# Interleaving attention steps with the u and g projections, with the g norm's root on ScalarE and the transposes after the first norm in groups of four tiles

### What does this kernel compute?

```python
mod   = silu(c) @ w_ada + b_ada                  # 6 x 2048: shift, scale, gate (twice)
h     = x * (1 + scale_mix) + shift_mix          # same for 256 context tokens -> k_ctx, v_ctx
q, k, v, u, g = split(h @ w_in)                  # 1024, 256, 256, 1024, 1024 columns
q, k  = axial_rope(q), axial_rope(k)
attn  = softmax(window of 384 keys + 256 context keys + sink) @ v      # 8 heads, 2 kv heads
g     = layer_norm(gelu(g)) * ln_g + ln_b
gm    = gelu(u) * (w_s[h] @ g[chunk of 128] + b_s)                     # 8 heads
x1    = layer_norm(ALPHA * x + gate_mix * (concat(attn, gm) @ w_out))
ff    = relu((x1 * (1 + scale_mlp) + shift_mlp) @ w_ff1) ** 2 @ w_ff2
out   = layer_norm(ALPHA * x1 + gate_mlp * ff)
```

### Which lines change?

The two first tiles of q are projected before the attention steps, between the transposes of k, and their first use no longer waits on the context tiles. Q gets a buffer per head and tile (`QT[h][t]`) instead of one per head, and k its own rotation buffers (`KR`). In `at_step` the scores move ahead of the transposes of q and of the denominators (`at_den`), and a w_ada group or its second stage stands in the middle of the step, in the main bank that the step does not use. The five attention steps without a main group now have the first five groups of g. For g's norm, 12 small VectorE instructions (an inverse root by iteration) become one addition, a `Sqrt` on ScalarE and a reciprocal, and the root, the normalisation and the mixing come one tile later. After the first norm, the transposes are made for four tiles at once, so that one instruction evacuates 128x512 instead of 128x128. One w_ada group moves from g to the output projection.

```diff
-        QT = [mk("QT%d" % h, "B", h * 2048, BF16, [TOK]) for h in range(8)]
+        QT = [[mk("QT%d_%d" % (h, t), "B", h * 2048 + t * 256, BF16, [128]) for t in range(NT)] for h in range(8)]
...
+        Wq0 = wload("win", 0)
+        q_mm(Wq0, 0, PSB[2])
+        kv_tr(6)
+        kv_evac(8)
+        kv_tr(7)
+        kv_evac(9)
+        rope(PSB[2], 0, 4, 1, QR[0])
+        q_mm(Wq0, 1, PSB[3])
+        rope(PSB[3], 0, 4, 2, QR[1])
...
-        def at_step(main, qphase, mid=None, tail=None, tail_act=None):
+        def at_step(main, qphase, mid=None, tail=None, ada=None, idle=None):
...
-            if ok(k - 1):
-                at_den(k - 1)
             if ok(k - 3):
                 at_ot(k - 3)
             if ok(k - 1):
                 at_tr(k - 1, 0, "scalar" if qphase else "vector")
+            if ok(k):
+                at_scores(k)
+            if ok(k - 1):
+                at_den(k - 1)
             if mid is not None:
                 mid()
-            if ok(k):
-                at_scores(k)
-            if main is not None:
-                mm_part(pb.ap, pairs[8:], rds, pb, False, True)
+            if ada is not None:
+                ada_chunk(ada, idle)
+            else:
+                ada_flush(idle)
+            mm_part(pb.ap, pairs[8:], rds, pb, False, True)
...
-        while at_k[0] < NP + 3:
-            at_step(None, False)
...
-            newton_rstd(mv)
+            act(gg.ap[:, half * 512:(half + 1) * 512], pb.ap, AF.Gelu_apprx_tanh, [pb], [gg])
+            vec(lambda e: e.bn_stats(out=st.ap[:, half * 6:(half + 1) * 6], in_=gg.ap[:, half * 512:(half + 1) * 512]), [gg], [st])
+            if half == 1:
+                vec(lambda e: e.bn_aggr(out=mv.ap[:, 0:2], in_=st.ap[:, 0:12]), [st], [mv])
+                vec(lambda e: e.tensor_scalar(out=mv.ap[:, 2:3], in0=mv.ap[:, 1:2], scalar1=EPS, scalar2=None, op0=ALU.add), [mv], [mv])
+
+        def g_rstd(t):
+            mv = MV[t]
+            act(mv.ap[:, 3:4], mv.ap[:, 2:3], AF.Sqrt, [mv], [mv])
+            vec(lambda e: e.reciprocal(out=mv.ap[:, 4:5], in_=mv.ap[:, 3:4]), [mv], [mv])
...
-        for t in range(NT):
-            g_mm(t, 0)
-            ada_flush()
-            if t >= 1:
-                g_z(t - 1)
-            g_mm(t, 1)
-            g_gelu(t)
-            if t >= 1:
-                g_mix(t - 1)
-            if t in g_ada:
-                ada_chunk(g_ada[t])
+        for gi in range(2 * NT):
+            t, half = gi // 2, gi % 2
+            attn = at_k[0] < NP + 3
+            pb = mains[gi % 2] if attn else PSB[gi % 4]
+            pairs = [(HT[k].ap[:, (t + 1) * 128:(t + 2) * 128], Wg[half].ap[:, k, :]) for k in range(16)]
+
+            def g_tail(t=t, half=half, pb=pb):
+                g_gelu(t, half, pb)
+                if half == 0 and t >= 1:
+                    g_rstd(t - 1)
+                if half == 1 and t >= 1:
+                    g_z(t - 1)
+            if attn:
+                at_step((pb, pairs, [Wg[half]] + HT), False, tail=g_tail, idle=mains[(gi + 1) % 2])
+            else:
+                mm_group(pb.ap, pairs, [Wg[half]] + HT, [pb])
+                ada_flush()
+                g_tail()
+            if half == 0 and t >= 2:
+                g_mix(t - 2)
+            if gi in g_ada:
+                ada_chunk(g_ada[gi])
...
-        def ln1_tr(t):
-            zb = ZB[t % 2]
-            for i in range(2):
+        def ln1_trg(tg):
+            for kk in range(8):
                 pt_ = bank()
                 ptb = pt_.ap.bitcast(BF16)
...
+                transposes([(ptb[:, (j * 4 + t) * 128:(j * 4 + t + 1) * 128], ZB[t].ap[:, (2 * kk + j) * 128:(2 * kk + j + 1) * 128]) for j in range(2) for t in range(4)],
+                           ZB, [pt_])
+                for j in range(2):
+                    k = 2 * kk + j
+                    src, dst = ptb[:, j * 512:(j + 1) * 512], H2Tall.ap[:, k, tg * 512:(tg + 1) * 512]
+                    wr = H2T[k][4 * tg:4 * tg + 4]
+                    if kk % 2 == 0:
+                        act(dst, src, AF.Identity, [pt_, A2, B2], wr, bias=B2.ap[:, k:k + 1], scale=A2.ap[:, k:k + 1])
...
-        wo_ada = {(0, 3): 18, (1, 3): 19}
+        wo_ada = {(0, 3): 17, (1, 3): 18, (2, 3): 19}
...
+            if t == 5:
+                ln1_trg(0)
             if t >= 1:
                 ln_rstd(t - 1)
                 ln1_zb(t - 1)
-            if t >= 2:
-                ln1_tr(t - 2)
...
-                            if gi == 0:
-                                ln1_tr(NT - 1)
+                            if gi == 4:
+                                ln1_trg(1)
                             ffn1_group(W1[c], c, m, tg, sq_on_act=True)
```

More of the change, by code:

```diff
@@ L240, in build_program @@
         P.regions["A"].remove(Xall)
-        QT = [mk("QT%d" % h, "B", h * 2048, BF16, [TOK]) for h in range(8)]
+        QT = [[mk("QT%d_%d" % (h, t), "B", h * 2048 + t * 256, BF16, [128]) for t in range(NT)] for h in range(8)]
         QTall = mk("QTall", "B", 0, BF16, [8, TOK]); P.regions["B"].remove(QTall)
-        ZB = [mk("ZB%d" % i, "B", 8192 + i * 4096, BF16, [2048]) for i in range(2)]
         HID = [[mk("HID%d_%d" % (k, g), "B" if k < 8 else "W3", (k % 8) * 2048 + g * 1024, BF16, [512]) for g in range(2)] for k in range(16)]
@@ L264, in build_program @@
         QR = [mk("QR%d" % i, "C", 20480 + i * 1024, BF16, [512]) for i in range(3)]
+        KR = [mk("KR%d" % i, "C", 23552 + i * 512, BF16, [256]) for i in range(3)]
         LN1G = mk("LN1G", "W3", 0, F32, [2048])
@@ L281, in build_program @@
         OB = [dmk("OB%d" % i, BF16, [256]) for i in range(2)]
+        ZB = [mk("ZB%d" % i, "B", 8192 + i * 4096, BF16, [2048]) for i in range(2)] + [mk("ZB%d" % (2 + i), "D", PM[0].lo + i * 4096, BF16, [2048]) for i in range(2)]
+        assert PM[0].lo + 8192 <= OB[1].hi
         GG = [mk("GG0", "A", 53248, F32, [1024]), mk("GG1", "D", PM[0].lo, F32, [1024])]
@@ L304, in build_program @@
         AC = [AC0, AC1]
-        NWT = dmk("NWT", F32, [8])
         TMPW = [mk("TMPW%d" % i, "B", i * 2048, F32, [512]) for i in range(2)]
@@ L394, in build_program, with ada_stage2 @@
         ada_pend = []
-        def ada_stage2(n):
+        def ada_stage2(n, pb2=None):
             chunk, q = n // 4, n % 4
-            pb2 = bank()
+            pb2 = pb2 or bank()
             if chunk in (2, 5):
@@ L420, in ada_stage2, with ada_flush, ada_chunk @@
             vec(fn2, [pb2, BADAT], [mc])
-        def ada_flush():
+        def ada_flush(pb2=None):
             while ada_pend:
-                ada_stage2(ada_pend.pop(0))
-        def ada_chunk(n):
+                ada_stage2(ada_pend.pop(0), pb2)
+        def ada_chunk(n, pb=None):
             W = wload("ada", n)
             lhs = LB if n < 8 else LF
-            pb = bank()
+            pb = pb or bank()
             def fng(te):
@@ L521, in kv_evac @@
             pb = kv_bank[t]
-            rope(pb, 0, 2, t, QR[t % 3])
+            rope(pb, 0, 2, t, KR[t % 3])
             vec(lambda e: e.tensor_copy(out=Vb[t].ap, in_=pb.ap[:, 256:512]), [pb], [Vb[t]])
@@ L527, in kv_tr @@
             ptb = pt_.ap.bitcast(BF16)
-            qr = QR[t % 3]
+            qr = KR[t % 3]
             transposes([(ptb[:, h * 128:(h + 1) * 128], qr.ap[:, h * 128:(h + 1) * 128]) for h in range(2)], [qr], [pt_])
@@ L545, in build_program @@
         kv_mm(9, PSB[1])
-        for k in range(16):
-            act(HCT[k].ap, CTXT.ap[:, k, :], AF.Identity, [CTXT, MODCOL[0], MODCOL[1]], [HCT[k]],
-                bias=MODCOL[0].ap[:, k, 1:2], scale=MODCOL[1].ap[:, k, 1:2])
         kv_tr(4)
@@ L552, in build_program, with q_mm @@
         kv_evac(7)
+        for k in range(16):
+            act(HCT[k].ap, CTXT.ap[:, k, :], AF.Identity, [CTXT, MODCOL[0], MODCOL[1]], [HCT[k]],
+                bias=MODCOL[0].ap[:, k, 1:2], scale=MODCOL[1].ap[:, k, 1:2])
+        def q_mm(W, t, pb):
+            mm_group(pb.ap, [(HT[k].ap[:, (t + 1) * 128:(t + 2) * 128], W.ap[:, k, :]) for k in range(16)], [W] + HT, [pb])
+        Wq0 = wload("win", 0)
[7 more added lines that the diff above has]
+        rope(PSB[3], 0, 4, 2, QR[1])
         def ctx_k(hk, pb):
@@ L560, in ctx_v @@
             act(VC.ap[:, tb, :], pb.ap[:, 0:256], AF.Copy, [pb], [VC])
[L561 to L567, removed]
+        ctx_k(0, PSB[4])
         kv_tr(8)
-        ctx_v(1, PSB[5])
+        ctx_k(1, PSB[5])
         kv_tr(9)
+        ctx_v(0, PSB[6])
+        ctx_v(1, PSB[7])
         wfree(Wkv)
+        for i in range(2):
+            pb = PSB[2 + i]
+            mm_group(pb.ap, [(ONESB.ap, WST.ap[:, 4 * i:4 * i + 4, :].rearrange("p a b -> p (a b)"))], [ONESB, WST], [pb])
+            for hh in range(4):
+                h = 4 * i + hh
+                vec(lambda e, pb=pb, hh=hh, h=h: e.scalar_tensor_tensor(out=BB.ap[:, h * 128:(h + 1) * 128], in0=pb.ap[:, hh * 128:(hh + 1) * 128], scalar=BCOL.ap[:, h:h + 1],
+                    in1=BB.ap[:, h * 128:(h + 1) * 128], op0=ALU.mult, op1=ALU.add), [pb, BCOL, BB], [BB])
```

(79 more changed lines are left out.)

### What does the profiler show before the change?

One profiled execution on the slowest core, in us unless ns is written; L12 is line 12 of the kernel. 1 busy time (PEld: TensorE's weight loads), 2 busy tenths in 40 slices (PEclk: granted clock), 3 DMA queues, 4 the chain that ended last, 5 costly groups with the idle time before them and its releaser, 6 DMA issues.

```text
span 1663.8 us, 20047 instructions; the slowest of 8 cores (1642.9 to 1663.8 us)
## 1 busy us (share of the span) xinstructions
PE 1404.1 (84%) x7430; PEld 675.1 (41%) x7430; DVE 705.9 (42%) x1391; ACT 305.8 (18%) x565; POOL 47.0 (3%) x91
## 2 busy tenths in 40 slices
PE   1244787789877679979999999999999999999993
PEld 1022444445433334434444444444444444444341
DVE  0000355577545565677124422244311333113698
ACT  0111334545431100283210011100011000111000
POOL 1100000000000000000000000000000000000000
PEclk9855899999888889989999999999999999999997
DMA  9999954455553299535882525252525252526412
GB/s 177 189 214 217 193 92 83 83 99 106 102 107 71 51 242 202 107 58 108 147 150 51 101 51 101 52 102 51 102 51 102 51 102 51 102 51 128 97 79 101
DMA packets 21216, 179.94 MB, mean 108 GB/s; under 512 B 3200, under 2 KB 6016, under 8 KB 10112
## 3 DMA queue, kind: packets, MB, share of 16 engines
q0 software_dynamic: 12912, 153.59, 48.9%
q1 hardware_dynamic: 8208, 25.07, 4.6%
HBM read 311.26 MB, written 8.39 MB: 192 GB/s over the span
## 4 chain that ended last, share of the span: by engine, by line
PE 68%; DVE 12%; DMA 11%; issue 6%; ACT 3%; DVEq 0%; another core or an unknown queue 0%; ACTq 0%; POOL 0%; SPq 0%; POOLq 0%
PE psd L335 29%; PE ps L335 28%; PE ps L475 5%; DMA regW<-w_ada 5%; DMA regC<-xT 3%; DMA regC<-w_ff 2%; DVE regD L596 2%; DMA regA<-x_tm 1%; ACT regD L324 1%; DVE regA L875 1%; PE ps L343 1%; DVE regA L809 1%; DVE regA L963 1%; DVE regD L958 1%; PE ps L435 1%
## 5 line engine op out<-in xcount | busy, mean ns | idle before, releaser
L335 PE MATMUL psd<-regC,regW 128*128 128x512 bf16 (+1 forms) x1088 | 237.5, 378 | 5.2 <-ACT regC L324 5.2
L335 PE MATMUL ps<-regC,regW 128*128 128x512 bf16 x1056 | 233.8, 382 | 0.0
L335 PEld LDWEIGHTS psd<-regC,regW 128*128 128x128 bf16 x1088 | 107.0, 99 | 132.7 <-issue 7.9
L335 PEld LDWEIGHTS ps<-regC,regW 128*128 128x128 bf16 x1056 | 103.9, 99 | 126.9 <-issue 4.9
L324 ACT ACTIVATE regD<-ps 128x512 f32<-128x512 f32 (+1 forms) x90 | 56.5, 628 | 522.8 <-PE ps L335 508.7
L947 DVE TENSOR_TENSOR regW<-regD 128x512 bf16<-128x512 f32 x64 | 44.3, 692 | 196.2 <-ACT regD L324 196.2
L335 PE MATMUL ps<-regW 128*128 128x512 bf16 x480 | 113.4, 379 | 0.0
L335 PE MATMUL psd<-regW,regB 128*128 128x512 bf16 x480 | 113.4, 379 | 0.0
L335 PE MATMUL ps<-regW,regB 128*128 128x512 bf16 x480 | 113.4, 379 | 0.0
L335 PE MATMUL psd<-regW 128*128 128x512 bf16 x480 | 113.4, 379 | 0.0
L958 DVE TENSOR_TENSOR regD<-ps,regD 128x512 f32<-128x512 f32 x64 | 44.2, 690 | 109.1 <-PE ps L335 109.1
(11 more groups left out here) (148 smaller groups left out, 1517.6 us busy)
## 6 DMA issues: line engine op xcount, KB each, us to landing
regW<-w_ff POOLq DMA_DIRECT2D x31, 2048.0 KB, 14.0
regW<-w_ada POOLq DMA_DIRECT2D x24, 2048.0 KB, 16.1
regW<-w_in POOLq DMA_DIRECT2D x7, 2048.0 KB, 16.6
regC<-xT POOLq DMA_DIRECT2D x16, 640.0 KB, 44.4
regA<-x_tm SPq DMA_DIRECT2D x8, 1024.0 KB, 24.4
regW<-w_out POOLq DMA_DIRECT2D x4, 2048.0 KB, 21.0
y<-regA SPq DMA_DIRECT2D x7, 1024.0 KB, 3.9
regD<-b_ada SPq DMA_DIRECT2D x8, 256.0 KB, 46.8
```

What stands on the lines that cost most here:

```text
L335: ins = te.matmul(ps_ap, lhsT=l, rhs=r, start=(i == 0), stop=(i == n - 1))
```

### How fast was the old version?

| | |
|---|---|
| measured, median of 3 (lowest to highest) | 1664.29 us (1661.51 to 1668.94) |
| profiled execution: time, span of the slowest core | 1665.34 us, 1663.8 us |
| spans of the eight cores | 1642.9 to 1663.8 us |
| busy: PE, DVE, ACT | 1404.1, 705.9, 305.8 us |
| PE busy in 250 to 270 us (q with attention) | 14.19 us, granted clock 0.94 |
| PE busy in 390 to 410 us (u with attention) | 18.93 us, clock 1.00 |
| PE busy in 450 to 470 us (attention without a main group) | 13.91 us, clock 0.91 |
| PE busy in 510 to 530 us (g) | 11.24 us, clock 0.76 |
| PE busy in 590 to 610 us (output projection begins) | 10.16 us, clock 0.89 |
| PE busy in 730 to 750 us (first norm ends) | 14.10 us, clock 0.74 |
| PE busy in 790 to 1664 us (MLP) | 844.63 of 874 us, clock 0.99 |

### Did it help?

Run time went down by 6.1%.

| | before | after |
|---|---|---|
| undisturbed runs, lowest to highest | 1661.51 to 1668.94 us | 1563.37 to 1564.58 us |
| ratio, 95% interval | 1 | 0.9394, 0.9372 to 0.9416 |
| span of the slowest core in the profile | 1663.8 us | 1561.8 us |
| granted clock of that core | 0.935 | 0.953 |

The ratio makes the kernel 6.1% faster, 101 us of 1664.5 us. Two other runs of the changed kernel, 1590.78 and 1762.52 us, had one die slower at a lower clock and are left out of the ratio.

The account below looks back on a forecast made before the run. Up to the MLP, chains across engines hold TensorE, not its own work. Terms 20 + 5 + 5 + 28 + 12 - 2 = 68 us, 64 us after new waits, give 1600 us, range 1572 to 1632 us.

Parts of the forecast that it names:

- The step of q: Attention steps under q: next scores directly follow the exponentials, 7.2 us a step, so 14 steps give about 20 us.
- the w_ada groups in u: Steps of u, called nearly full: about 5 us gained, mostly where w_ada groups waited for a main bank.
- g: VectorE's chain alone, 10.4 us a tile, falls to some 8 us; with five attention steps filled by its groups, 28 us.
- The strongest counter-case: Mid-step w_ada groups and roots stretch u and g steps by 1 us, q stays 8.7 us: about 1675 us; slower 0.03.
- the load of x: Between g and the norm: the wait of 23.34 us stays and only moves forward.
- The norm and the output projection: Norm's stretch: four-tile evacuations and transposes under the MLP give 12 us; the added w_ada group costs about 2 us.
- the earlier start: Before the attention steps: the earlier start of q gives about 5 us.
- new waits: Whole kernel: some of the 68 us sum will be lost in new waits, leaving 64 us.

### Why the time fell by more than forecast

A main group is the 16 matmuls of a projection onto one bank, and attention work stands between its two halves; a w_ada group is a side group of matmuls for the modulation, with a small second stage one step later that needs VectorE's copy of its result.

**The main cause.** Most of the gain is made in the attention steps under q and u: 53.4 of 102.0 us in the profile (32.2 in q, 21.2 in u). In q it is the order of instructions inside the step. With the old order alone put back, the 14 steps of q went from 92.7 to 120.4 us (124.9 before the change) and the kernel was 34 us slower (29 us by the spans of the profiles). In u it is the place of the w_ada groups. With these groups alone moved to the end of a step, into the bank of its main group (under q as under u), the 16 steps of u went from 96.6 to 125.7 us (117.8 before the change) and the kernel was 42 us slower (35 us by the spans).

**The step of q was read rightly, but only half of its chain.** The forecast had a step of q fall from 8.74 to 7.2 us, since ScalarE's queue reaches the exponentials late, and 14 steps give 20 us. They gave 32.2 us: a step took 8.92 us on average before and 6.62 us after, and one without a w_ada group 6.33 us. The part that the forecast explained did not shrink: from the maxima to the exponentials it was 3.97 us and is now 4.36 us (237.46 to 241.82 us). The other part did, from the exponentials to the next maxima: 4.77 us before, 1.97 us after. The 7.2 us leave some 3 us for it, and that is the estimate that failed. The timeline of the kernel before, in an earlier step of q than the one that the forecast used, shows what was given away:

```profile
257.07 0.42 DVE L611 TENSOR_TENSOR regD<-regD 128x1 f32<-128x1 f32 x2 [1.25 <-ACT regD L324]
...
257.69 0.29 DVE L654 COPY regC<-ps 128x256 bf16<-128x256 bf16 x1
...
258.13 0.38 PE L343 MATMUL ps<-regD,regC 128*128 128x128 bf16 x4 [1.45 <-DVE regC L654]
...
259.36 0.32 PE L587 MATMUL psd<-regA,regB 128*128 128x384 bf16 x1 [0.84 <-ACT regB L324]
...
260.01 0.82 DVE L596 TENSOR_REDUCE regD<-psd 128x1 f32<-128x640 f32 x1 [2.02 <-PE psd L592]
```

VectorE sits 1.25 us until ScalarE is through with the exponentials, because the denominators (L611) are next in its queue. Behind them waits the copy (L654) that frees the bank; for it wait the transposes of q on TensorE (1.45 us); for the copy of their result on ScalarE wait the scores (0.84 us); and only then come the maxima. The scores and the maxima belong to the chain of attention; the denominators, the copy, the transposes and their copy do not, and the change lets them run beside it. The forecast named the denominators and the copy, but it had no row for what they cost and put an estimate of 7.2 us for the new step; the step timed in it was one in which the wait of the scores for ScalarE does not occur. With the denominators alone moved ahead again the steps of q took 8.8 us more, with the full old order 27.7 us (19 to 28 us, by core). It is the pair that hurts: a wait at the head of one in-order queue becomes long only where another engine has work behind it that it could do later.

The rest of the gain in q, 32.2 less 27.7 us, was not tried apart. Two things can make it: the three w_ada groups in q, which at the end of the steps cost 5.7 us in the bank of the main group, and the last step of q, which before the change also held the two matmuls for the bias of g's mixing and took 11.11 us, against 9.35 us with the old order alone put back. Of the 32.2 us, 7.9 us are the same work of TensorE at a higher clock: over the steps of q PE is busy 95.52 us at a clock of 0.95 before, and 87.62 us at 1.00 after.

**The forecast priced the w_ada groups in u at 5 us; they were worth nearly all of the 21.2 us.** The old order alone, with the groups in their new place, cost only 1.8 us in u. The forecast called the steps of u nearly full; the one stretch shown of them, 20 us, has PE busy 18.93 us. Over all 16 steps before the change PE was idle 15.3 of 117.8 us and its clock was 0.94; after it PE is idle 0.3 of 96.6 us and the clock is 1.00. The two rows, before and after, for the steps of u:

```profile
343.60:461.40 117.80, 102.49 (x862) 61.72 (x861) 78.93 (x216) 56.56 (x112) 3.17 (x6) 0.94 0.56 101
```

```profile
304.90:401.50 96.60, 96.30 (x870) 59.91 (x869) 80.19 (x218) 56.93 (x112) 3.17 (x6) 1.00 0.78 132
```

So 15.0 us are idle time and 6.2 us are the same matmuls at the higher clock. The second part was missing from the sum altogether. In the kernel before, the four groups stood behind a step, two of them in the bank of its main group and two in the other bank. Those in the main group's bank and their second stages waited for VectorE's copy of the main group (L744), 7.6 us in all; behind the other two the next main groups waited (L475), 6.0 us. These are the waits of TensorE over the steps of u before the change:

```profile
PE ps L435 <- DVE regA L744: 4.0, 2, 2.3
PE ps L475 <- DVE regD L611: 4.0, 2, 2.0
PE ps L475 <- DVE regD L415: 2.0, 2, 1.0
PE ps L401 <- DVE regA L744: 1.8, 1, 1.8
PE ps L409 <- DVE regA L744: 1.8, 1, 1.8
```

Behind some of them, not all, the half group ran at half the clock:

```profile
417.21 1.25 PE L435 MATMUL ps<-regW,regD 128*32 128x512 bf16 x16 [2.26 <-DVE regA L744]
...
418.39 3.34 PE L475 MATMUL ps<-regA,regW 128*128 128x512 bf16 x8
```

A wait of 2.26 us cost 1.45 us more in the next half group, which takes 1.89 us at the full clock. The Trainium skill, page "TensorE: Matmul & The Clock Gate", section "HAM oscillation — how this bites in real kernels", says that a kernel whose TensorE pauses again and again between short bursts pays for the fall of the clock each time. This trace agrees over the steps as a whole, where the granted clock was 0.94 with the pauses and 1.00 without, but not for each pause: behind the first waits of this stretch, 1.78 us each, the half groups took 1.90 and 1.89 us.

The new place needs both of its parts. With the groups at the end of the step but in the free bank, the kernel was 29 us slower: now the next main group waited, 14.7 us over the steps of u, for VectorE to empty that bank. The 16 steps took 111.3 us so, and 125.7 us with all groups in the main group's bank; the kernel before, with two of each kind, lies between with 117.8 us. In the middle of a step VectorE has half a main group, 1.89 us, and the attention work behind it before anybody wants the bank.

**g gave 34.5 us where 28 were forecast, and that it came so near is in part luck.** The forecast put g on VectorE's chain alone, 10.4 us a tile, and let it fall to 8 us. It fell to 8.71 us. With the iteration put back on VectorE the stretch was 8.3 us longer and the kernel 9 us slower; with the last attention steps run before g, 8.5 us longer and about 11 us slower. The other 18 us of this stretch were not tried apart, but the traces show a term that the forecast did not have. Before the change only four of the seven intervals between tiles were 10.4 to 10.6 us; the three that held the second stage of a w_ada group were 13.4, 19.9 and 20.1 us, 22 us more than 10.4 us each. The second stage of such a group (L409) stood on TensorE ahead of the tile's other main group and waited for VectorE's copy (L441), which stood behind the norm and the mixing; VectorE then waited for the GELU of that main group (L787):

```profile
DVE regD L787 <- ACT regD L324: 19.1, 3, 6.8
...
PE ps L409 <- DVE regD L441: 16.4, 3, 6.9
```

After the change two such groups are left in g, the wait of the second stage is 6.5 us in two, and the longest interval is 12.6 us. So VectorE did not hold g alone.

**The strongest counter-case did not come.** It let the roots on ScalarE and the mid-step groups stretch every step of u and g by 1 us while the steps of q stay at 8.7 us. The steps of u fell from 7.36 to 6.04 us on average. In g the root's round trip holds VectorE for 1.03 us in the tile shown and never longer in this stretch, since ScalarE is otherwise free and VectorE has one other instruction to do. The timeline of the changed kernel:

```profile
437.09 0.15 DVE L768 TENSOR_SCALAR regD<-regD 128x1 f32<-128x1 f32 x1
437.19 0.69 DVE L765 BATCH_NORM_STATS2 regD<-regD 128x6 f32<-128x512 f32 x1
437.32 1.28 ACT L325 ACT_TABLE_LOAD   x1 [0.48 <-DVE regD L768]
...
438.62 0.20 ACT L325 ACTIVATE regD<-regD 128x1 f32<-128x1 f32 x1
...
438.92 0.16 DVE L773 RECIPROCAL regD<-regD 128x1 f32<-128x1 f32 x1 [1.03 <-ACT regD L325]
```

The Trainium skill, page "ScalarE: Activation LUTs", section "What ACT_TABLE_LOAD costs", gives about 1283 ns for the load, and this trace agrees with 1.28 us. It adds a drain of about 1380 ns for each switch; here the root starts 0.02 us after the load ends, so the measurement decides for 1.3 us.

**x, the norm and the MLP.** The forecast that the load of x only moves was right (23.34 and 24.23 us). The norm and the output projection gave 18.1 us against 10 forecast, but 9.7 us of this came back in the MLP, so that 8.5 us stayed. About 6 us of the return are the 64 transposes of the second four tiles, which now stand in the MLP (646.2 to 652.1 us, 2.1 us of it a wait for VectorE). Another 3.3 us are a new wait of TensorE for w_ada: its weights are loaded into the slot that the last output projection frees. Before the change the slow end of the norm covered that load. This is read from the two traces only; the norm was not tried alone.

**Why the range missed.** Of the 38 us between forecast and profile, 12 are the step of q, 16 the w_ada groups in u, 6.5 are g, 1.6 are the earlier start, and 4 were taken off for new waits; against them stand 0.9 us for x and 1.6 us less than forecast behind it. The two large errors go the same way: in q and in u TensorE lost most of its idle time (29.3 to 5.1 us and 15.3 to 0.3 us), and with it 14.1 us at the lower clock that the forecast had not priced. The steps that failed are therefore two terms of the sum: 7.2 us for a step of q, which measured 6.62 us on average, and 5 us for u, which measured 21.2 us.

### What carries over to other kernels?

In a software pipeline over in-order engines, look at what stands ahead of the chain's next instruction in each queue: a small instruction that waits for another engine belongs behind everything that could already run, and work off the chain (here the transposes of q) behind the chain's own. A side group placed inside a pipelined step should take the bank that the step leaves idle, and early enough that the engine that empties it has time before the next user; here the end of the step cost 24 to 29 us in the idle bank and 35 to 42 us in the busy one (by the spans, by the ratios). When pricing a wait of TensorE, count that the next matmuls may run at the lower clock. And a side group's second stage, which needs a copy from another engine, should not stand ahead of a main group that could already run: in g three such places went with 22 us before the change, though this was not tried apart.

### What was not expected of the hardware?

A pause of about 2 us of TensorE in a busy stretch can be enough to see the next half group at 2.9 to 3.6 us instead of 1.89 us. Yet the length of the pause alone does not decide. In the kernel before, two pauses of 1.78 us were followed by 1.90 and 1.89 us, a third of 1.78 us by 3.57 us. With the w_ada groups at the end of a step in the main group's bank, the longest pause of u, 2.40 us, was followed by a half group of 1.90 us. With them in the free bank, a pause of 2.23 us was followed by seven matmuls in 1.67 us, and one of 1.49 us by seven in 2.56 us. What else decides was not tried. One more thing: where the list of waits names an engine, the true one can be another. ScalarE was named for waits that ended 0.36 us behind VectorE's last reading of the bank, as they did where VectorE was named.
